# Two edits to a one-core kernel: the order of VectorE and ScalarE beside the key and value weights, and a 512-wide pass in the experts' loop

## The diff under test

In kv and mvmk, DVE handles the two ada pieces ada(1,i+1) and ada(0,i+2) ahead of the low half of weights i+4, not behind it, and ACT and DVE copy a chunk's results out one weight piece earlier. SP's loads stay in the order they had; only the code that writes them is shorter. At the start of the scan stage PE's wait for `evac[1]` moves behind the first two pieces of its first chunk. In the experts' loop all downs but the first go through `down_wide`: the high half of a weight block multiplies the rows' low and high halves in one matmul of 512 columns, the low half multiplies the high rows in one of 256. The two 256-column parts of each of the four banks 0 to 3 must then be summed: ACT copies the first part out, DVE adds the second (`add_halves`), and ACT does the Gelu in place.

```diff
@@ PE, scan stage @@
                         if q == 1:
+                            pe.wait_ge(evac[1], EVAC0["rgmo"])
                             turn_pairs(head_src, 8, 4, rt_full)
...
                             pe.wait_ge(evac[0], e0)
-                            pe.wait_ge(evac[1], e0)
@@ PE, experts @@
+                    def down_wide(c):
+                        for k in range(KT):
...
+                            for b in range(4):
+                                w = weights(j, (k % PIECE_KT) * CHUNK + b * P, P)
...
+                                mm = pe.matmul(ps[:, b, :].rearrange("p (s n) -> p s n", s=2), w[0], halves_2(k), start=(k == 0), stop=(k == KT - 1))
+                                if k < KT - 1:
+                                    mm = pe.matmul(ps[:, b, TOK:], w[1], high_2(k), start=False, stop=False)
...
-                        pe.wait_ge(hid_act, r * 2 + (LAG + off - 1))
-                        down(down_chunk(r, off), 2 * ((LAG + off + 1) % 2), lambda j: None)
...
+                            pe.wait_ge(hid_act, r * 2 + (LAG + off))
+                            down_wide(down_chunk(r, off))
@@ ACT, kv (mvmk alike) @@
-                    for m in range(4):
-                        split_act(sc, kv_chunk(m), (3,))
-                        split_act(sc, kv_chunk(m + 1), range(3))
-                        sc.wait_ge(piece_used[3], place(kv_chunk(m), 1, 1))
-                        out_kv(m // 2, m % 2)
+                    for i in range(PIECES - 1, kv_out_at(3)):
+                        split_act(sc, kv_chunk(i // PIECES), (i % PIECES,))
+                        m = (i + 1 - kv_out_at(0)) // PIECES
+                        if m >= 0 and i + 1 == kv_out_at(m):
+                            sc.wait_ge(piece_used[3], place(kv_chunk(m), 1, 1))
+                            out_kv(m // 2, m % 2)
@@ ACT, experts @@
-                            gelu(r * 2 + (LAG + off), off, down_chunk(r, off))
...
+                            sc.wait_ge(piece_used[3], place(down_chunk(r, off), 1, 1))
+                            sc.copy(hid_out[:, off, :].rearrange("p (b n) -> p b n", b=4), ps[:, 0:4, 0:TOK]).then_inc(hid_sum, 1)
+                            sc.wait_ge(hid_sum, r * 4 + 2 * off)
+                            sc.activation(hid_out[:, off, :], hid_out[:, off, :], ACT.Gelu).then_inc(hid_act, 1)
@@ DVE, kv @@
+                        for i in range(PIECES * m, PIECES * (m + 1)):
+                            ada_at(1, i + 1)
+                            ada_at(0, i + 2)
+                            low_at(i + PIECES)
+                            if i % PIECES == 0:
+                                dve.wait_ge(piece_used[3], place(kv_chunk(m), 1, 1))
+                                evacuate()
@@ DVE, experts @@
+                    def add_halves(r, off):
+                        dve.wait_ge(hid_sum, r * 4 + (2 * off - 1))
+                        h = hid_out[:, off, :].rearrange("p (b n) -> p b n", b=4)
+                        dve.tensor_tensor(h, h, ps[:, 0:4, TOK:], ALU.add).then_inc(hid_sum, 1)
...
                         gates(r * 2 + off + 1, 1 - off, r * 32 + 32 + 32 * off)
+                        if not first:
+                            add_halves(r, off)
                         split_dve(dve, up_chunk(r, off), (3,))
```

More of the change, by code:

```diff
@@ L276, in ada_used, with kv_out_at @@
             return sum(kv_chunk(m)) + 2 + i
+        def kv_out_at(m):
+            return PIECES * (m + 1) + 2
         def ada_sums(n):
@@ L901, in build_program @@
         up_read = sem("up_read")
-        yacc_zero = sem("yacc_zero")
+        hid_sum = sem("hid_sum")
         h_sum = sem("h_sum")
@@ L941, in load_ada, with load_at @@
                 sp.dma_start(ring[:, j, :], t["stream"][ada_place(ADA_L + 2 * m + i), j]).then_inc(piece_full[j], 16)
[L943 to L958, removed]
+            def load_at(i):
+                load_weights(i // PIECES, i % PIECES)
+            for i in range(PIECES - 1):
+                load_at(i)
+            load_ada(0, 0, 0)
+            load_at(PIECES - 1)
+            load_ada(0, 1, 0)
+            load_ada(0, 0, 1)
+            for i in range(KV_ADA * PIECES):
+                load_at(i + PIECES)
+                for n, at in ((1, i + 1), (0, i + 2)):
+                    if at < KV_ADA * PIECES:
+                        load_ada(at // PIECES, n, at % PIECES)
             with sp.Fori(2 * PAIR0["kv"] + ADA_CHUNKS + KV_ADA + 1, gates1) as c:
@@ L1758, in down_up @@
                     def down_up(r, off, first):
-                        pe.wait_ge(hid_act, r * 2 + (LAG + off - 1))
-                        down(down_chunk(r, off), 2 * ((LAG + off + 1) % 2), lambda j: None)
+                        if first:
+                            pe.wait_ge(hid_act, LAG - 1)
+                            down(down_chunk(r, off), 2 * ((LAG + 1) % 2), lambda j: None)
+                        else:
+                            pe.wait_ge(hid_act, r * 2 + (LAG + off))
+                            down_wide(down_chunk(r, off))
                         if first:
@@ L2057, in out_m @@
                                 sc.copy(raw_c[:, b, :], ps[:, b, 0:TOK]).then_inc(evac[1], 1)
[L2058 to L2062, removed]
+                    for i in range(kv_out_at(3), KV_ADA * PIECES + 2 * PIECES - 1):
+                        split_act(sc, kv_chunk(i // PIECES), (i % PIECES,))
+                        if i + 1 == kv_out_at(4):
+                            sc.wait_ge(piece_used[3], place(kv_chunk(4), 1, 1))
+                            out_m(0, 0)
+                    sc.wait_ge(piece_used[3], place(kv_chunk(5), 1, 1))
+                    out_m(0, 1)
                 elif name == "mqrq":
@@ L2813, in out_kv @@
                                .then_inc(evac[par], 1)
+                    ada_at(0, 0)
+                    low_at(PIECES - 1)
+                    ada_at(1, 0)
+                    ada_at(0, 1)
                     for m in range(4):
@@ L2835, in _ @@
                     stream_kv(4, keep_early)
-                    split_dve(dve, kv_chunk(5), (3,))
                     split_dve(dve, kv_chunk(6), range(3))
@@ L3295, in down_up @@
                                 split_dve(dve, down_chunk(r, off + 1), (dc - 1,))
-                    with dve.Fori(0, (GROUPS - LAG) // 2) as r:
+                    down_up(0, 0, True)
+                    down_up(0, 1, False)
+                    with dve.Fori(1, (GROUPS - LAG) // 2) as r:
                         for off in range(2):
-                            down_up(r, off)
+                            down_up(r, off, False)
                     for g in range(GROUPS - LAG, GROUPS):
```

55 lines of the change are left out of this document (30 added, 25 removed).

## What the kernel has to compute

```python
def _layer(x, ctx, c, c_ctx, ...):
    sh1, sc1, gt1, sh2, sc2, gt2 = split(silu(c) @ w_ada + b_ada)          # "ada": 2048 x 12288
    rq, rk, rv, rg, mq, mk, mv, mo, mg, gr, gm = split(modulate(x) @ w_in)  # keys and values of x
    crq, crk, crv, ...                         = split(modulate(ctx) @ w_in)  # and of ctx
    ... retention, mLSTM, merge ...
    x = x + gt2 * _peer(modulate(x, norm2_g, sh2, sc2), ...)

def _peer(h, ...):                       # 16384 experts, 16 chosen per head and token
    ...
    act = gelu(einsum('thkd,td->thk', expert_down[eid], tb))
    return einsum('thk,thkd->td', g * act, expert_up[eid])
```

## Where the time went without the edit

| | |
|---|---|
| median of 3 runs | 3946.69 us (3944.96 to 3958.2) |
| profiled execution | 3957.74 us, its span 3955.9 us |
| PE busy | 3773.8 us, 95% of the span, 21042 matmuls |
| DVE, ACT busy | 2352.2 us (59%), 1549.7 us (39%) |
| mean granted TensorE clock | 0.977 |

### Profiler output for the unedited kernel

One profiled execution on the slowest core, in us unless ns is written; L12 is line 12 of the kernel. 1 busy time (PEld: TensorE's weight loads), 2 busy tenths in 40 slices (PEclk: granted clock), 3 DMA queues, 4 the chain that ended last, 5 costly groups with the idle time before them and its releaser, 6 DMA issues.

```text
span 3955.9 us, 49916 instructions
## 1 busy us (share of the span) xinstructions
PE 3773.8 (95%) x21042; PEld 3213.1 (81%) x21042; DVE 2352.2 (59%) x3127; ACT 1549.7 (39%) x1518; POOL 101.0 (3%) x145
## 2 busy tenths in 40 slices
PE   8999999999999679799999989999999999999998
PEld 6776777777777467697888889999999999988886
DVE  3455654436554366647664558867655565567777
ACT  3443544333443331125543343345533333333333
POOL 0000000000000000001000000000000000000000
PEclk8999999999999889899999999999999999999999
DMA  5545565645555436634356644555666666666664
GB/s 207 194 167 193 195 235 188 248 151 192 200 213 210 169 146 251 240 128 149 133 182 238 222 141 175 192 203 218 237 231 219 222 221 220 233 227 243 232 241 173
DMA packets 117959, 799.30 MB, mean 202 GB/s; under 512 B 13137, under 2 KB 13521, under 8 KB 29457
## 3 DMA queue, kind: packets, MB, share of 16 engines
q1 hardware_dynamic: 96704, 692.73, 48.3%
q0 software_dynamic: 18768, 82.96, 5.6%
q10 hardware_dynamic: 2304, 20.97, 1.3%
HBM read 752.57 MB, written 44.04 MB: 201 GB/s over the span
## 4 chain that ended last, share of the span: by engine, by line
PE 52%; DVE 6%; DMA 3%; ACT 2%; issue 2%; DVEq 0%; ACTq 0%; POOLq 0%; POOL 0%; SPq 0%
PE ps L289 16%; PE ps L291 16%; PE ps L290 16%; DMA ring<-in_stream_dram 3%; DVE ring_r L303 2%; PE ps L1676 1%; DVE z L2786 1%; ACT high L297 1%; PE ps L1535 1%; DVE z L3133 0%; DVE act L2897 0%; PE ps L1412 0%; PE ps L1484 0%; PE ps L1498 0%; DVE z L3129 0%
## 5 line engine op out<-in xcount | busy, mean ns | idle before, releaser
L297 ACT CAST high<-ring 128x2048 fp32r<-128x2048 f32 x384 | 733.7, 1912 | 1333.4 <-DMA ring<-in_stream_dram 1328.3
L303 DVE TENSOR_TENSOR ring_r<-ring,high 128x2048 fp32r<-128x2048 f32 x384 | 878.9, 2291 | 632.6 <-ACT high L297 629.0
L291 PE MATMUL ps<-high,act_r 128*128 128x512 f32 x1888 | 742.7, 393 | 0.0
L289 PE MATMUL ps<-high,z_r 128*128 128x512 f32 x1856 | 733.2, 395 | 1.4 <-DVE z L3251 1.2
L290 PE MATMUL ps<-ring_r,z_r 128*128 128x512 f32 x1856 | 727.3, 392 | 0.0
L290 PE MATMUL ps<-act_r,high 128*128 128x256 f32 x2496 | 707.8, 284 | 0.0
L2309 DVE TENSOR_TENSOR ring_r<-ring,high 128x2048 fp32r<-128x2048 f32 x176 | 402.6, 2290 | 458.4 <-ACT high L1784 456.8
L289 PE MATMUL ps<-act_r,high 128*128 128x256 f32 x2304 | 657.0, 285 | 9.8 <-DVE ring_r L303 9.4
L291 PE MATMUL ps<-act_r,ring_r 128*128 128x256 f32 x2304 | 652.9, 283 | 0.0
L289 PE MATMUL ps<-high,h_r 128*128 128x512 f32 x1472 | 598.7, 407 | 47.3 <-DVE ring_r L2309 17.6
L290 PE MATMUL ps<-ring_r,h_r 128*128 128x512 f32 x1472 | 579.4, 394 | 0.0
(11 more groups left out here) (474 smaller groups left out, 3172.3 us busy)
## 6 DMA issues: line engine op xcount, KB each, us to landing
ring<-in_stream_dram SPq DMA_DIRECT2D x656, 1024.0 KB, 4.8
hidden<-z POOLq DMA_DIRECT2D x32, 512.0 KB, 3.8
gate_matrix<-z ACTq DMA_DIRECT2D x8, 2048.0 KB, 6.4
r<-gate_matrix POOLq DMA_DIRECT2D x32, 512.0 KB, 6.7
z<-hidden POOLq DMA_DIRECT2D x32, 512.0 KB, 7.1
r<-in_w_ple_dram POOLq DMA_DIRECT2D x2, 2048.0 KB, 9.7
merge_gates<-r ACTq DMA_DIRECT2D x8, 512.0 KB, 5.1
r<-merge_gates POOLq DMA_DIRECT2D x4, 1024.0 KB, 5.2
```

Source lines behind the costliest of these rows:

```text
L289: pe.matmul(out, lhs[0], rhs[0], start=start, stop=False)
L291: return pe.matmul(out, lhs[1], rhs[0], start=False, stop=stop)
L297: sc.copy(high[:, j, :], ring[:, j, :]).then_inc(piece_high[j], 1)
L303: dve.tensor_tensor(ring_r[:, j, :], ring[:, j, :], high[:, j, :], ALU.subtract).then_inc(piece_low[j], 1)
```

## Measured

The edit cost 0.87% of the run time.

| | before | changed kernel |
|---|---|---|
| median, us | 3945.8 (3944.2 to 3958.2, 4 runs) | 3980.4 (3974.9 to 3995.0, 4 runs) |
| ratio | | 1.0087, 95% interval 1.0051 to 1.0122 |
| profiled execution: time, span | 3957.74, 3955.9 | 3974.92, 3973.3 |

The changed kernel is 34.6 us slower by the medians, and 17.2 by the profiled executions. Those two differ in something that the change does not touch: the stretch of slow clock at the start of the program was 27.31 us long in the execution of before and 6.83 in the one after. PE starts its 301st matmul at 83.8 us in the one and at 75.0 in the other. Other waits ahead of the keys and values bring the difference to 12.3 us (their stage starts at 1414.15 and at 1401.81). So I compare stages from their own starts.

What follows compares the result with a forecast made beforehand. PE bounds the experts' loop (busy 709.97 of 710 us), but waits around the keys and values. Terms -31 + 2 + 62 = +33 us, added to the median 3946.7, give 3980 us; 8-in-10 range 3945 to 4005.

Steps and rivals of the forecast that it cites:

- Keys and values, -31: In kv and mvmk, the new order removes PE's waits and some slow clock: -31 us, bounds -20 and -36.
- low halves: Keys and values: PE's eight waits for low halves of weight pieces should go, -8.2 us.
- ada sums: Keys and values: the ada sums are done well before the middle of chunk 4, so PE's wait goes, -5.2 us.
- chunk 5: Start of chunk 5 in keys and values: PE's wait for ACT's copies falls from 14.4 us to 2, -12.4.
- small matmuls: Keys and values: the 64 small matmuls behind the ada sums should begin at full clock, -3.5 us (0 to 6.9).
- The rival in which the new course gains little: Keys and values: side-by-side loads stretch the load-and-split cycle past 10.9 us; only 12.4 us won, total 3998; chance 0.06.
- Scan, +2: Scan stage start: PE's 4.51 us wait goes, but 5 to 7 us stand at piece 3; 0 to +3, taken +2.
- The wide pass, -0.81 per down: Experts' loop: a 512 and a 256 matmul replace three of 256, saving 12.6 ns x 64 per down, 13 downs.
- The stall, 3.6 us: Experts' ups: PE, due at quarter 2 at +10.92, waits for a chain ending +14.5: 3.6 us in 13 turns.
- The clock, 2.0 per turn: Experts' loop: a stretch at granted clock 0.50 follows each wait, losing 1.6 to 2.6 us, taken 2.0 per turn.
- the one without a slow clock: Rival in the experts' loop: the stall comes but the clock stays up, total +7 us or 3954; chance 0.14.
- the one without a stall: Rival in the experts' loop: halves' sum and piece 3's rounding fit ahead of quarter 2; -40 us or 3907; chance 0.08.

Runs made afterwards that it cites:

- Columns side by side: Changed kernel without its loop stall (one ACT, one DVE reorder), wide pass reading 512 adjacent columns, so wrong results: 3910.8 us, downs of 22.59 us.
- the filled stall: Changed kernel with twelve unread matmuls of 512 columns ahead of PE's wait at quarter 2 of the ups: 3960.7 us, ratio 1.0028.
- the subtractions earlier: Changed kernel without its loop stall (one ACT, one DVE reorder), DVE's scan-start subtractions ahead of parts of the convolution: 3913.0 us, ratio 0.9906.

## Review

### Why the prediction was right

Forecast 3980, measured 3980.4; the mechanisms are the ones that it names, and two of its sizes were off. That the two times agree to half a microsecond is luck: the runs of the changed kernel spread over 20 us, and the two errors of size cancel in part.

- **Keys and values, -31.** -31.2 in the profile, to the start of mqrq; -35 by the medians of the run with that part alone. By terms: low halves -7.8 for -8.2; ada sums -5.2; chunk 5 -12.5 for -12.4; small matmuls -4.1 for -3.5; start of chunk 5 -1.3 for -1.4. The bounds that the prediction gives for this part, -20 and -36, don't follow from its own terms: with waits of 8 back and the clock as before they make -18, with all of the 6.9 at the small matmuls -34. The rival in which the new course gains little falls: the margin of 0.4 us per piece was enough.
- **Scan, +2.** +1.6 in the changed kernel and +1.4 with the moved wait alone, from the start of mqrq to the last matmul of the stage's weight chunks. The stall moved by three pieces, as forecast.
- **The wide pass, -0.81 per down.** This is the term that was mis-sized: 0.44. I priced the pair as one matmul of 512 by the ups' rows and one of 256 by the downs', 347.1 ns in all; it takes 353, so the pair saves 6.9 ns over the old three and not 12.6. The starts in the trace show the surplus: a 256 begins 236 ns after the 512 ahead of it, where a 512 in the ups takes 227; the next 512 follows after 117. Columns side by side did not change it. Both of a pair write the same bank, which the old pieces of a down did too; why the 512 is slower there stays open.
- **The stall, 3.6 us.** The thirteen gaps between starts ahead of quarter 2 average 3.81 us; less the 0.23 from start to start without a wait, 3.58. The chain ends at +14.46, forecast +14.5. That it is a matter of order is shown by two runs: one moved instruction on ACT took it to half a microsecond, a second one on DVE to nothing.
- **The clock, 2.0 per turn.** 11 of the 13 waits were followed by a stretch at 0.50, ten of 3.41 us and one of 6.83. What the loop lost beyond the waits is 59.8 + 5.7 - 13 x 3.58 = 19 us, 1.5 per turn, and the filled stall gives the same by the medians. I had 1.6 as the lower bound, from a stretch with PE busy throughout, and left out that some turns would have none: ups of 25.4 and 25.5 us show two. PE's idle in these two turns was 3.40 and 3.29 us, and in the others 3.24 to 4.47, so its length does not tell the turns with a slow stretch from those without; what does stays open. The trace of before has a like case beside the two that the prediction read: an idle of 2.20 us (PE at 1576.76) that no slow stretch followed. With the wide downs alone it was 2.0 per turn. The Trainium skill's rule (TensorE: Matmul & The Clock Gate, HAM oscillation — how this bites in real kernels) that such a gap per turn brings the slow clock back at every turn is borne out for 11 of 13.

The sum of the loop was +62 and came out at +59.8; the wide pass gave 5 us less than forecast, and the clock took 7 us less. So the total is nearer than its terms, by luck. Of the rivals, the one without a slow clock falls with the filled stall, and the one without a stall with the thirteen waits.

### What to carry to other kernels

Count the slack of an accumulate-and-release chain before putting anything into it: here 0.28 us stood against 3.8 us of added work, and the gain that paid for it was 0.44. When one engine must wait for a sum of another's, put what third engines need ahead of that wait in its queue; the order of two steps was worth 68 us by the medians (66 in the profiles), the pass itself 5.7 in the profile and nothing that the times can tell. And an idle that cannot be removed may be worth filling: here, in 11 of 13 turns, what followed it ran at half the clock, and with the idle filled nothing did.

### What was unexpected in the hardware

- **DVE beside POOL.** The twelve scalings of 128x256 took 1.31 us each beside POOL's products. With the subtractions earlier, the last of them ran behind the last product and took 0.34 (from 1761.54; the next instruction starts at 1761.91). Multiply-adds of 128x255 went 1.43 apart beside POOL and 0.40 after; ACT's scalings 0.40 beside the same POOL. The Trainium skill (SBUF — State Buffer, SBUF: two separate sides) says that DVE and GpSimd take a shared pair of ports as an exclusive lock, for instructions of two inputs out of SBUF or in a two-port mode, so that one blocks while the other runs; the rows agree, down to POOL's product of 3.34 us beside a subtraction of 3.34. Which of the two conditions holds for the scalings no row here shows. At 0.34 the twelve would take some 4 us in place of 15.8 (an estimate), so the scan's stall seems to be of this making and not of twelve instructions as such. That is read from the rows: no run took POOL's products away.
- **The start of the program.** The slow clock behind the first matmuls lasted 6.83, 10.24, 17.07, 20.48 or 27.31 us in the profiled executions, and PE's 301st matmul started between 75.0 and 84.1 us. That is up to 9 us for the same work at the same place, where the four runs of the kernel before, in the table above, spread over 14.
- **A useless matmul can pay.** Twelve per turn, 156 in all, made the changed kernel 20 us faster.
